# Ten modulation products of each layer summed on VectorE, with four of them moved from the third attention stage to the fourth gate

## The diff under test

Units 18 to 23 stay in `attention(3)`, and units 14 to 17 move behind them: to the fourth gate's tiles and the output product. The order of the weight loads follows. For all ten units VectorE now multiplies slice k of the weights by the condition value of that partition and adds it to a running sum `mod_sums` (128 x 256, one for each of the two conditions); TensorE then adds the 128 partitions with four matmuls against a matrix of ones, one for each column group, with 128 columns for the two conditions together. The 16 VectorE operations of a unit are spread over up to three steps ahead of the unit in `attention(3)`, and over two gate tiles in the fourth gate. A unit's `raw` buffer is free when its sum is done.

```diff
-MOD_ORDER = [i for p in range(4) for i in (p, p + 4)] + list(range(8, 24))
+LATE_MOD = list(range(14, 18))
+LATE_BANK = (3, 3, 6, 7)
+MOD_ORDER = [i for p in range(4) for i in (p, p + 4)] + list(range(8, 14)) + list(range(18, 24)) + LATE_MOD
...
-    units += gate(1, 0) + gate(1, 1) + mods(2) + gate(1, 2) + mods(1) + gate(1, 3) + mods(1) + gate(2, 0)
+    units += gate(1, 0) + gate(1, 1) + gate(1, 2) + gate(1, 3) + gate(2, 0)
     units += [("uq", 0, False, li)] + gate(2, 1) + [("ukv", 0, False, li)] + mods(2) + gate(2, 2) + mods(1) + gate(2, 3)
-    units += mods(2) + gate(3, 0) + mods(1) + gate(3, 1) + gate(3, 2) + gate(3, 3)
-    units += [("out", (dh, kh), True, li) for dh in range(2) for kh in range(2)]
+    units += mods(2) + gate(3, 0) + mods(1) + gate(3, 1) + mods(1) + gate(3, 2) + mods(1) + gate(3, 3) + mods(1)
+    out = [("out", (dh, kh), True, li) for dh in range(2) for kh in range(2)]
+    units += out[:1] + mods(1) + out[1:]
...
+def sum_parts(br):
+    parts, ready = {}, 0
+    for step, items in enumerate(FILL[br]):
+        for kind, q in items:
+            if kind == "mod" and MOD_AT[q] >= SUM_MOD:
+                steps = list(range(max(ready, step - 3), step))
+                for k in range(KD):
+                    parts.setdefault(steps[k * len(steps) // KD], []).append((q, k))
+                ready = step
+    return parts
...
-                def mod_direct(i):                              # TensorE
-                    mod_rows(li, i, mod_col(i))
+                def mod_summed(i):
+                    pe.wait_ge(mod_sum.sem, now(mod_sum, MOD_AT[i] - SUM_MOD + 1))
+                    c0, turns = mod_col(i), mod_sums[i % 2][:].rearrange("p w (b g j) -> p g w b j", g=4, j=32)
+                    for g in range(4):
+                        last = mm(ps[32 * g:32 * g + 32, c0:c0 + P].rearrange("p (w b j) -> p w b j", w=2, j=32), ones[:, 0:32], turns[:, g], start=True, stop=True)
+                    last.then_inc(mod_mm.sem, 1)
...
+                    if m in (4, 6):                             # gate_tile(m)
+                        mod_summed(LATE_MOD[m // 2 - 2])
...
                 out_sweep(0, 0, range(T))
+                for i in LATE_MOD[2:]:
+                    mod_summed(i)
                 out_sweep(0, 1, range(T))
...
+                def sum_part(i, k):                             # VectorE
+                    u = UNIT_AT[li, "mod", i]
+                    if k == 0:
+                        ve.wait_ge(raw_loaded[HOME[u]].sem, loaded_count(u))
+                        if MOD_AT[i] - 2 >= SUM_MOD:
+                            ve.wait_ge(mod_mm.sem, now(mod_mm, MOD_AT[i] - 1))
+                    for w in range(2):
+                        total, weights, by = mod_sums[i % 2][:, w, :], raw[HOME[u]][:, 256 * k:256 * k + 256], cond[:, KD * w + k:KD * w + k + 1]
+                        if k == 0:
+                            ins = ts(total, weights, by, None, ALU.mult)
+                        else:
+                            ve.wait_ge(vstep.sem, sum_step[w])
+                            ins = stt(total, weights, by, total, ALU.mult, ALU.add)
...
                         if br == 1 and 1 <= i <= 4 * T:         # VectorE, one step of an attention
                             probs_normed(head0 + i - 1)
+                        for q, k in SUM_PARTS[br].get(i, ()):
+                            sum_part(q, k)
                         for kind, q in filling(br, i):
...
                 attention(3)
-                ve.wait_ge(mod_done.sem, now(mod_done, 20))
-                scale(1, 0, 8)
...
                     stt(mix_lo[:, m, :], acc[:, m, :], 0.5, mix_hi[:, m, :].bitcast(F32), ALU.mult, ALU.subtract).then_inc(mix_done.sem, 1)
+                    if m in (3, 5):
+                        take_summed(LATE_MOD[m // 2 - 1])
+                    for k in range(KD // 2) if m else ():
+                        sum_part(LATE_MOD[(m - 1) // 2], KD // 2 * ((m - 1) % 2) + k)
+                for k in range(KD // 2, KD):
+                    sum_part(LATE_MOD[3], k)
+                for i in LATE_MOD[2:]:
+                    take_summed(i)
+                ve.wait_ge(mod_done.sem, now(mod_done, 20))
+                scale(1, 0, 8)
```

More of the change, by code:

```diff
@@ L123, in shape_constants @@
     return out
-MOD_ORDER = [i for p in range(4) for i in (p, p + 4)] + list(range(8, 24))
+LATE_MOD = list(range(14, 18))
+LATE_BANK = (3, 3, 6, 7)
+MOD_ORDER = [i for p in range(4) for i in (p, p + 4)] + list(range(8, 14)) + list(range(18, 24)) + LATE_MOD
+MOD_AT = {i: n for n, i in enumerate(MOD_ORDER)}
 PAIR_AT = {(g, dh, kh): 4 * g + 2 * dh + kh for g in range(2) for dh in range(2) for kh in range(2)}
@@ L245 @@
 EARLY = 10
-DIRECT_MOD = 14
+SUM_MOD = 14
 def fill_order(br):
-    n, at = br - 1, (8, 14, 18)[br - 1]
+    n, at = br - 1, (8, 14, 14)[br - 1]
     gate = lambda c: ("gate", 16 * n + c)
     branch = lambda c: ("branch", 16 * n + c)
-    mod, row = (lambda k: ("mod", at + k)), (lambda k: ("mod_row", at + k))
+    mod, row = (lambda k: ("mod", MOD_ORDER[at + k])), (lambda k: ("mod_row", at + k))
     if br == 1:
@@ L264, in fill_order @@
     for k, where in enumerate((5, 13, 21, 29) if br == 2 else (5, 13, 21, 29, 35, 41)):
-        items[where:where] = [mod(k), row(k) if at + k < DIRECT_MOD else None]
+        items[where:where] = [mod(k) if br == 3 else None, None]
     if br == 2:
@@ L275 @@
 FILL = {br: fill_order(br) for br in (1, 2, 3)}
+def sum_parts(br):
[8 more added lines that the diff above has]
+    return parts
+SUM_PARTS = {br: sum_parts(br) for br in (1, 2, 3)}
 FILLS = [("gate", c) for c in range(EARLY)]
@@ L416, in build @@
         mod_row = at("mod_row", [P, 2, 256], offset=OTR + 17824)
+        mod_sums = [at("mod_sum0", [P, 2, 256], offset=BASE + 66560), at("mod_sum1", [P, 2, 256], offset=CACHE)]
         gs = at("gs", [P, 4, HALF], offset=TMP)
@@ L475, in mod_col @@
         def mod_col(i):
-            return FILL_BANK[("mod", i)] * BANK
+            return LATE_BANK[LATE_MOD.index(i)] * BANK if i in LATE_MOD else FILL_BANK[("mod", i)] * BANK
         def mod_t_col(i):
@@ L521, in build @@
         vec_t, vec_done = Signal("vectors_transposed"), Signal("vectors_ready")
-        mod_mm, (row_done, mod_t) = Signal("mod_product", 24), (Signal(n, DIRECT_MOD - 8) for n in ("mod_row_ready", "mod_transposed"))
+        mod_mm, (row_done, mod_t) = Signal("mod_product", 24), (Signal(n, SUM_MOD - 8) for n in ("mod_row_ready", "mod_transposed"))
         ahead_done = Signal("modulation_ahead", 4)
+        mod_sum = Signal("mod_summed", 24 - SUM_MOD)
         mvec_t, mvec_done = Signal("mod_vectors_transposed"), Signal("mod_vectors_ready")
@@ L673, in left_bank @@
             kind, q = item
-            if kind == "mod" and q >= DIRECT_MOD:
-                return mod_done, q - 3
+            if kind == "mod" and MOD_AT[q] >= SUM_MOD:
+                return mod_done, MOD_AT[q] - 3
             return {"gate": (g_out, q + 1), "branch": (b_read, q + 1), "mod": (row_done, q - 7), "mod_row": (mod_done, q - 3)}[kind]
@@ L731, in raw_released @@
             if kind == "mod":
-                return [(mod_mm, counts(li)(mod_mm, MOD_ORDER.index(i) + 1))]
+                return [(mod_sum, counts(li)(mod_sum, MOD_AT[i] - SUM_MOD + 1))] if MOD_AT[i] >= SUM_MOD else [(mod_mm, counts(li)(mod_mm, MOD_ORDER.index(i) + 1))]
             return [(mla_mm, counts(li)(mla_mm, {"uq": 5 + T, "ukv": 7 + T + 2 + T + 1}[kind]))]
@@ L1100, in fill @@
                         pe.wait_ge(sig.sem, now(sig, count))
-                    mod_form = mod_direct if item[0] == "mod" and item[1] >= DIRECT_MOD else mod_unit
+                    mod_form = mod_summed if item[0] == "mod" and MOD_AT[item[1]] >= SUM_MOD else mod_unit
                     {"gate": gate_chunk, "branch": branch_chunk, "mod": mod_form, "mod_row": mod_transpose}[item[0]](item[1], **part)
@@ L1350, in slot @@
                         pe.wait_ge(b_read.sem, now(b_read, 32))
-                        pe.wait_ge(mod_done.sem, now(mod_done, 14))
+                        pe.wait_ge(mod_done.sem, now(mod_done, 10))
                     if k >= 4:
@@ L1443, in branch_tile @@
                     s4 = 4 * (m % 2)
+                    if m in (4, 6):
+                        pe.wait_ge(mod_done.sem, now(mod_done, MOD_AT[LATE_MOD[m // 2 - 2]] - 3))
                     for k in range(2):
@@ L1453, in _ @@
                 pe.wait_ge(b_read.sem, now(b_read, 48))
-                pe.wait_ge(mod_done.sem, now(mod_done, 20))
+                pe.wait_ge(mod_done.sem, now(mod_done, 16))
                 for v in range(2):
@@ L1478, in out_sweep @@
                             pe.wait_ge(out_read.sem, now(out_read, t + 1))
+                        if kh == 0 and dh == 1 and t == 3:
+                            pe.wait_ge(mod_done.sem, now(mod_done, 20))
                         for k4 in range(4):
@@ L1831, in attention @@
                         for kind, q in filling(br, i):
```

(23 more changed lines are left out.)

## The program it belongs to

```python
def modulation(cond, w_mod, b_mod):
    m = jax.nn.silu(cond) @ w_mod + b_mod          # cond (b, 1024), w_mod (1024, 6144)
    return jnp.split(m[..., None, :], 6, axis=-1)
...
shift1, scale1, gate1, shift2, scale2, gate2 = modulation(cond, p['w_mod'], p['b_mod'])
h = rmsnorm(x, p['g_mix']) * (1 + scale1) + shift1
...                                                 # four branches: retention, window, differential, latent attention
gates = jax.nn.sigmoid((h @ p['w_gate'] + p['b_gate']).reshape(b, l, N_BRANCH, D_MODEL))
mixed = jnp.sum(gates * branches, axis=2) @ p['w_out']
x = x + gate1 * mixed
h2 = rmsnorm(x, p['g_ffn']) * (1 + scale2) + shift2
```

## Baseline

| | before |
|---|---|
| time, median of 3 runs | 2325.72 us (2322.67 to 2325.81) |
| span of the profiled execution | 2320.6 us |
| TensorE busy (PE) | 2286.9 us, 99% |
| VectorE busy (DVE) | 1272.8 us, 55% |
| ScalarE busy (ACT) | 926.8 us, 40% |
| GpSimd busy (POOL) | 747.8 us, 32% |
| PE in the chain that ended last | 92% |

### Profiler output for the unedited kernel

The page is one execution under the profiler, slowest core; times in us unless marked ns, Lnnn a source line. Parts: engine busy times, 40 slices in busy tenths (PEclk is TensorE's granted clock), DMA queues, the critical chain, the costliest instruction groups (busy, mean ns, idle before and its releaser), DMA issues.

```text
span 2320.6 us, 40593 instructions
## 1 busy us (share of the span) xinstructions
PE 2286.9 (99%) x17116; PEld 2061.5 (89%) x17116; DVE 1272.8 (55%) x2230; ACT 926.8 (40%) x1767; POOL 747.8 (32%) x498
## 2 busy tenths in 40 slices
PE   7999999999999999999999999999999999999998
PEld 6888898888989998998988879888889899899897
DVE  4446458644336763763663473685444467547556
ACT  3335346633335331331363352555442443223223
POOL 0331321111333544543422303121123435544442
PEclk9999999999999999999999999999999999999999
DMA  9313222223232324223242142222232332222211
GB/s 326 130 57 122 75 95 81 78 75 122 96 115 73 91 91 128 73 91 123 78 143 69 39 134 91 86 67 92 74 110 84 108 91 74 75 71 77 87 60 68
DMA packets 221907, 221.62 MB, mean 96 GB/s; under 512 B 10583, under 2 KB 191391, under 8 KB 221471
## 3 DMA queue, kind: packets, MB, share of 16 engines
q1 hardware_dynamic: 212999, 193.77, 26.2%
q10 hardware_dynamic: 8727, 25.27, 3.2%
HBM read 209.90 MB, written 9.11 MB: 94 GB/s over the span
## 4 chain that ended last, share of the span: by engine, by line
PE 92%; DVE 3%; ACT 3%; issue 1%; POOL 1%; DMA 0%; SPq 0%; POOLq 0%; DVEq 0%; ACTq 0%
PE ps L896 50%; PE ps L1027 12%; PE ps L1562 11%; PE ps L1484 4%; PE ps L1168 3%; PE ps L1185 2%; PE ps L916 1%; PE ps L1129 1%; PE ps L1144 1%; PE ps L992 1%; PE ps L1114 1%; PE ps L1150 1%; PE ps L1386 1%; PE ps L907 1%; POOL w_lo L855 1%
## 5 line engine op out<-in xcount | busy, mean ns | idle before, releaser
L855 POOL TENSOR_TENSOR w_lo<-raw,w_hi 128x512 fp32r<-128x512 f32 (+1 forms) x486 | 737.6, 1548 | 1550.7 <-ACT w_hi L1634 996.8
L896 PE MATMUL ps<-h_hi,w_hi 128*128 128x320 f32 (+2 forms) x2368 | 615.2, 312 | 0.0
L896 PE MATMUL ps<-h_lo,w_hi 128*128 128x320 f32 (+2 forms) x2368 | 607.0, 309 | 0.0
L896 PE MATMUL ps<-h_hi,w_lo 128*128 128x320 f32 (+2 forms) x2368 | 606.7, 309 | 0.0
L896 PEld LDWEIGHTS ps<-h_hi,w_hi 128*128 128x128 f32 x2368 | 412.8, 188 | 7.1 <-issue 4.6
L896 PEld LDWEIGHTS ps<-h_lo,w_hi 128*128 128x128 f32 x2368 | 413.4, 188 | 0.2
L896 PEld LDWEIGHTS ps<-h_hi,w_lo 128*128 128x128 f32 x2368 | 413.3, 188 | 0.0
L1634 ACT ACTIVATE w_hi<-raw 128x2048 fp32r<-128x2048 f32 (+2 forms) x110 | 203.8, 1852 | 268.5 <-PE ps L1562 94.6
L1562 PE MATMUL ps<-w_hi,a_hi 128*128 128x512 f32 x440 | 172.3, 392 | 0.6 <-POOL w_lo L855 0.6
L2646 DVE TENSOR_SCALAR conv<-u_pad,vcol 128x642 f32<-128x642 f32 x88 | 90.1, 1024 | 150.9 <-ACT u_pad L2071 149.3
L1562 PE MATMUL ps<-w_lo,a_hi 128*128 128x512 f32 x440 | 171.3, 389 | 0.0
(11 more groups left out here) (347 smaller groups left out, 3474.0 us busy)
## 6 DMA issues: line engine op xcount, KB each, us to landing
raw<-in_w_mod SPq DMA_DIRECT2D x44, 1024.0 KB, 5.1
raw<-in_w_up SPq DMA_DIRECT2D x88, 512.0 KB, 4.8
raw<-in_w_gate SPq DMA_DIRECT2D x32, 1024.0 KB, 5.3
raw<-in_w_in SPq DMA_DIRECT2D x16, 1024.0 KB, 5.2
raw<-in_w_down SPq DMA_DIRECT2D x16, 1024.0 KB, 5.1
w_br<-in_w_branch ACTq DMA_DIRECT2D x8, 1024.0 KB, 4.9
raw<-in_w_out SPq DMA_DIRECT2D x8, 1024.0 KB, 5.0
raw<-in_w_down SPq DMA_DIRECT2D x8, 768.0 KB, 4.4
```

Of the source, the lines that this page charges most:

```text
L855: ins = nc.gpsimd.tensor_tensor(w_lo[part_slot(li, s)][:, c0:c1], raw[HOME[u]][:, c0:c1], w_hi[part_slot(li, s)][:, c0:c1].bitcast(F32), A ...
L896: ins = mm(out, w_at(w_hl[wi]), at_(x_hl[xi]), start=first and q == 0, stop=final and q == 2)
```

## On the chip

The edit cost 1.1% of the run time.

| | before | after |
|---|---|---|
| time, median | 2324.31 us (4 runs, 2322.67 to 2325.81) | 2349.53 us (4 runs, 2347.88 to 2355.0) |
| ratio | | 1.0113, 95% interval 1.0102 to 1.0125 |
| profiled execution: its time, its span | span 2320.6 us | 2350.82 us, span 2349.0 us |

The account below looks back on a forecast made before the run. The prediction took TensorE to bound both stages where the change acts. A saving of 14.6 us, less 2.5 us charged for late VectorE work over both layers, left about 2313.5 us, range 2306 to 2323 us.

Parts of the forecast that it names:

- TensorE bounds both stages: Latent attention and fourth gate: TensorE busy 105.81 of 106 and 69.14 of 70 us, so work removed should shorten the kernel.
- The short form costs 0.3 us: Summed unit on TensorE: 8 records, estimated 0.3 us against 1.03 us direct; 0.73 us less per unit, 14.6 us in all.
- A multiply-add takes 0.42 us: VectorE sums: 0.42 us per multiply-add of 256, 0.3 us per plain multiply, 6.5 us a unit; fits at about 80%.
- The moved units cost only the short form later: Four units leaving the differential attention: they relieve it and cost only the short form later.
- 2.5 us over both layers: Charge for row maxima, gated branch chunks or raw buffers for next gate or output weights coming late now and then.
- The way to the other side: Latent attention: VectorE falls behind, TensorE waits some 12 us per layer, about 2335 us; slower by over 0.2% given 0.10.

## Review

### Why the prediction was wrong

The forecast was a gain of about 12 us, and the kernel became 25 us slower. The main cause is a loop of waits in the fourth gate's tiles. VectorE's sum frees a weight buffer, and a 1 MB block loads into it. ScalarE waits for that block, to take its high part, and has the high part of the mix (the gated sum of the branches) behind it in its queue. VectorE needs the mix's high part before it goes on to the next sum. A turn took 22.5 and 21.7 us where TensorE needs 17.8 us for the two tiles. With ScalarE's two instructions exchanged and everything else of the change kept, the kernel took 2321.46 us in place of 2349.53 us, 0.13% faster than before the change (interval 0.04% to 0.22%).

Point by point:

- *TensorE bounds both stages, so work taken away should come off the end.* Half right. In the differential attention the four moved units had occupied 4.1 us of TensorE, but the stage became only 1.2 us shorter. All four stood right ahead of scores that wait for ScalarE's exponents, and in the changed kernel TensorE waits at these places for 0.25, 0.97, 0.68 and 0.68 us, 2.6 us in all. The stage became 1.2 us shorter too when only three quarters of their matmuls were left out. A profile that shows TensorE 99% busy does not show that each of its instructions is on the path: some fill a wait.
- *The short form costs 0.3 us, each of 20 units saves 0.73 us, 14.6 us in all.* The short form took 0.36 us, so a unit's price was nearly right and 20 units come to 13.4 us. That this sum comes off the end was wrong: with ScalarE's two instructions exchanged, so that the loop is out of the way, the two attentions gave 1.2 us + 1.2 us for each layer (the six units in the latent attention alone should have given 4.0 us), and the tiles and the output product took about 1.1 us + 1.0 us of it back, mostly for the late short forms (1.3 us for four).
- *A multiply-add takes 0.42 us, a plain one 0.3 us, and VectorE stays at about 80%.* Right where nothing runs beside it: eight multiply-adds in a row took 3.18 us, 0.40 us each, two plain multiplies 0.62 us, and in the latent attention VectorE was busy 83.25 of 106 us, 79%. But a busy share says nothing of what VectorE's work holds up.
- *The moved units cost only the short form later, and 2.5 us over both layers pay for row maxima, chunks or weight buffers that come late.* This is the step that failed. Buffers that the next gate or output weights want were named, but priced as single delays now and then. Each delay was handed on, through ScalarE's order, to the sum that frees the next buffer. Comparing the changed kernel with the one that has the two instructions exchanged, the tiles lost 5.7 and 7.2 us and the output product 11.7 and 6.1 us, 30.7 us over both layers where 2.5 us had been charged.
- *The way to the other side: VectorE falls behind in the latent attention, 12 us for each layer.* Wrong place, and its sum was off: 46.98 us and one and a half times 39 us are 105.5 us of VectorE's time in the stage's 106 us, not 106.5 us. With the sums in the latent attention alone the kernel took 2319.59 us, 0.18% faster than before (interval 0.08% to 0.27%). They do eat some of the gain: with ScalarE's two instructions exchanged, cutting each of those sums to 4 of 16 operations shortened that stage by 2.0 and 1.9 us.

The loop needs both its parts: with the late sums cut to 4 of 16 operations and ScalarE's old order the kernel took 2319.64 us, in one run.

The clock added to the loss. In the first layer the output product became 12.5 us longer. TensorE's wait for the last unit's sum is 8.7 us of that. Some 5 us of the wait come from the sum itself: its 14 multiply-adds took 10.69 us, beside GpSimd for most of that time, in place of 5.6 us at 0.40 us each. After a stretch of 9.9 us with this wait, in which TensorE was busy for 1.21 us, its granted clock was 0.50, the 1.2 GHz level, for 4.1 us, then 0.72 on average over 4 us, and 1.00 from 680 us on. From 672.51 to 680.05 us TensorE began 21 matmuls of the output product, 7.5 us, where at the full clock, 0.229 us each (120 in 27.48 us in the kernel with the two instructions exchanged), they take 4.8 us: about 2.7 us. The Trainium skill's page "TensorE: Matmul & The Clock Gate" (What's actually happening) names the two levels and says that the clock follows TensorE's recent activity; the trace agrees.

What stays open: in the differential attention 2.9 us of the 4.1 us did not come off, and the new waits for exponents are 2.6 us of them; with three quarters of the units' matmuls left out, the like waits (1.2 us) leave 0.7 us of 1.9 us unexplained. Whether the order of VectorE's row maxima has a part in it was not tried.

### What to carry to other kernels

When work that frees a buffer moves to another engine, follow the freed buffer round: who loads into it, who waits for that load, and what stands behind that waiter in its queue. If the freeing engine itself waits for something in that queue, the delays add up turn by turn; put the instruction that feeds the freeing engine ahead of the one that waits for the load. And before counting matmuls as saved time, look at what starts right behind them: where it waits for another engine, they were filling a gap.

### What the runs showed of the hardware

VectorE's sum operations stretch beside GpSimd's subtractions. The multiply-add of 128x256 had a median of 477 ns and a longest of 1522 ns; two plain multiplies took 0.62 us with GpSimd idle and 2.73 us beside it, and the last 14 multiply-adds of the first layer, most of them beside it, 10.69 us in place of 5.6 us at 0.40 us each:

```profile
L2193 DVE SCALAR_TENSOR_TENSOR mod_sum<-raw,cond,mod_sum x280: 468/477/1522, 457.2 to 1832.2; 128x256 f32<-128x256 f32 x140
...
661.18 10.69 DVE L2193 SCALAR_TENSOR_TENSOR mod_sum<-raw,cond,mod_sum 128x256 f32<-128x256 f32 x14
```

The Trainium skill's page "SBUF — State Buffer" (Who interferes with whom) says that a VectorE operation with two SBUF inputs and a GpSimd operation that reads SBUF exclude each other for a whole instruction. The trace agrees for the multiply-adds, which read the weights and the running sum: the longest is about one GpSimd subtraction (1538 ns) long. The plain multiplies read one such input; that they stretch too is what the rows show.
